# Two-block transformer layer on one core: filler moved within a head pair's inverse, a key scaling moved from ScalarE to VectorE, a weight split placed later

## What was changed

Three edits. In the opening, the split of the fifth weight unit stands behind the end of the first projection tile, no longer ahead of the norm. In `inverse`, the room behind `xm` goes from 1.4 to 0.3 and that behind `sb` from 0.9 to 2.0. The scaling of the keys, `kf = ta * ka + oka`, is a `tensor_scalar` of VectorE in `cumulate`, right behind the scan, and no longer an activation of ScalarE behind the exponents.

```diff
@@ make_plan, opening
-    splits(5)
     run(first_norm)
     state["held"] = held = []
     for n, g in enumerate(firsts):
         run(g)
         if n:
             shift(held[n - 1])
+        else:
+            splits(5)
     splits(6)
@@ inverse
         two("xm", p)
-        yield 1.4
+        yield 0.3
         two("sb", p)
-        yield 0.9
+        yield 2.0
         two("na", p)
         yield 0.7
@@ vector_program
         def cumulate(p):
             w.wait_ge(S["sgp"], p + 1)
             e.tensor_tensor_scan(sg[:], c("scan"), sg[:], 0.0, ALU.mult, ALU.add).then_inc(S["cum"])
+            w.wait_ge(S["tap"], p + 1)
+            w.wait_ge(S["setup"], 1)
+            w.wait_ge(S["sk"], p)
+            w.wait_ge(S["kn"], p)
+            e.tensor_scalar(kf[:], ta[:], v("ka", p), oka[:, p:p + 1], ALU.mult, ALU.add).then_inc(S["kf0"])
@@ scalar_program
-        def keys(p):
-
-            w.wait_ge(S["tap"], p + 1)
-            w.wait_ge(S["setup"], 1)
-            w.wait_ge(S["sk"], p)
-            w.wait_ge(S["kn"], p)
-            e.activation(kf[:], ta[:], ACT.Identity, scale=v("ka", p), bias=oka[:, p:p + 1]).then_inc(S["kf0"])
-
...
-                 "ta": rate, "exps": exponents, "kf": keys, "sq": key_square, "na": by_heads("na", lambda q: GA[q], slice(64, 128), "yo1"),
+                 "ta": rate, "exps": exponents, "sq": key_square, "na": by_heads("na", lambda q: GA[q], slice(64, 128), "yo1"),
```

## What the kernel has to compute

```python
def rwkv7_time_mix(h, w_in, mu, w0, w2, a0, a2, g2, k_k, k_a, r_k, lnx_g, lnx_b):
    proj = h @ w_in
    slab = token_shift(proj[..., :RWKV_COLS], mu)
    r, k, v, wd, ad, gd = jnp.split(slab, [...], axis=-1)
    log_w = -jax.nn.softplus(-(w0 + jnp.tanh(wd) @ w2)) - 0.5
    decay = jnp.exp(-jnp.exp(log_w.astype(jnp.float32)))
    a = jax.nn.sigmoid(a0 + ad @ a2)
    g = jax.nn.sigmoid(gd) @ g2
    kk = heads(k * k_k)
    kk = kk / jnp.maximum(jnp.sqrt(jnp.sum(jnp.square(kk), axis=-1, keepdims=True)), 1e-12)
    k = k * (1.0 + (a - 1.0) * k_a)
    y = delta_rule_scan(r_h, heads(decay), k_h, v_h, -kk, kk * a_h)
    ...
    bonus = (jnp.sum(r_h * k_h * r_k, axis=-1, keepdims=True) * v_h)
    return (y + bonus) * g, q_mem
```

## Baseline

| | before |
|---|---|
| median of three executions | 1522.81 us (1518.95 to 1523.15) |
| the profiled execution | 1518.95 us, span 1517.2 us |
| TensorE (PE) busy | 1462.2 us, 96% |
| VectorE (DVE) busy | 800.4 us, 53% |
| ScalarE (ACT) busy | 552.7 us, 36% |
| GpSimd (POOL) busy | 239.4 us, 16% |
| TensorE's share of the chain that ended last | 82% |
| TensorE busy, 22 to 38 us (opening) | 16.00 of 16 us |
| TensorE busy, 90 to 155 us | 60.62 of 65 us |
| TensorE busy, 155 to 205 us | 46.47 of 50 us |
| TensorE busy, 350 to 1517 us | 1148.37 of 1167 us |

### Profiler output for the unedited kernel

One profiled execution on the slowest core, in us unless ns is written; L12 is line 12 of the kernel. 1 busy time (PEld: TensorE's weight loads), 2 busy tenths in 40 slices (PEclk: granted clock), 3 DMA queues, 4 the chain that ended last, 5 costly groups with the idle time before them and its releaser, 6 DMA issues.

```text
span 1517.2 us, 26650 instructions
## 1 busy us (share of the span) xinstructions
PE 1462.2 (96%) x11374; PEld 1156.8 (76%) x11374; DVE 800.4 (53%) x1261; ACT 552.7 (36%) x942; POOL 239.4 (16%) x166
## 2 busy tenths in 40 slices
PE   7999999979999999999999999999999999999999
PEld 6867777756788888888788766767777888888887
DVE  5655566664564444535644358577554443443343
ACT  7444434363422221312442256545333221222221
POOL 0233333201200000000110012222322210220120
PEclk9999999999999999999999999999999999999999
DMA  8311011011223232333233133311222333323223
GB/s 323 112 30 44 30 30 44 23 52 58 70 87 108 84 108 87 98 97 97 84 97 96 58 107 96 94 56 53 83 92 89 97 97 98 97 85 109 84 88 107
DMA packets 39334, 130.89 MB, mean 86 GB/s; under 512 B 4272, under 2 KB 5296, under 8 KB 39216
## 3 DMA queue, kind: packets, MB, share of 16 engines
q1 hardware_dynamic: 39216, 129.18, 26.9%
HBM read 127.07 MB, written 2.10 MB: 85 GB/s over the span
## 4 chain that ended last, share of the span: by engine, by line
PE 82%; DVE 8%; ACT 4%; issue 3%; POOL 0%; POOLq 0%; ACTq 0%; DVEq 0%
PE bank L1047 79%; PE bank L1447 1%; DVE Wlo L1643 1%; ACT Whi L2090 1%; DVE qa L1754 1%; DVE z L1680 0%; DVE Xi L1886 0%; DVE qa L1752 0%; ACT Hhi L2171 0%; PE bank L1161 0%; DVE X L1725 0%; ACT kbr L2337 0%; ACT slab L2306 0%; PE bank L1237 0%; ACT tmpb L2205 0%
## 5 line engine op out<-in xcount | busy, mean ns | idle before, releaser
L1047 PE MATMUL bank<-Hhi,Whi 128*128 128x512 f32 x912 | 375.8, 412 | 11.6 <-DVE Wlo L1643 8.4
L1047 PE MATMUL bank<-Hhi,Wlo 128*128 128x512 f32 x912 | 360.9, 396 | 0.0
L1047 PE MATMUL bank<-Hlo,Whi 128*128 128x512 f32 x912 | 357.6, 392 | 0.0
L1047 PE MATMUL bank<-Uhi,Whi 128*128 128x512 f32 x736 | 290.9, 395 | 8.1 <-POOL Wlo L2418 3.1
L1047 PE MATMUL bank<-Uhi,Wlo 128*128 128x512 f32 x736 | 287.2, 390 | 0.0
L1047 PE MATMUL bank<-Ulo,Whi 128*128 128x512 f32 x736 | 287.0, 390 | 0.0
L2090 ACT CAST Whi<-Wraw 128x1024 fp32r<-128x1024 f32 (+1 forms) x216 | 222.9, 1036 | 164.2 <-PE bank L1047 148.2
L1643 DVE TENSOR_TENSOR Wlo<-Wraw,Whi 128x1024 fp32r<-128x1024 f32 (+1 forms) x175 | 224.2, 1282 | 98.9 <-ACT Whi L2090 98.8
L1047 PEld LDWEIGHTS bank<-Hhi,Whi 128*128 128x128 f32 x912 | 171.5, 188 | 66.0 <-issue 12.3
L1047 PEld LDWEIGHTS bank<-Hlo,Whi 128*128 128x128 f32 x912 | 171.9, 188 | 42.1
L1047 PEld LDWEIGHTS bank<-Hhi,Wlo 128*128 128x128 f32 x912 | 172.0, 189 | 34.0 <-issue 1.2
(11 more groups left out here) (292 smaller groups left out, 1571.8 us busy)
## 6 DMA issues: line engine op xcount, KB each, us to landing
Wraw<-in_wts SPq DMA_DIRECT2D x208, 512.0 KB, 3.5
bA<-in_biasA SPq DMA_DIRECT2D x12, 256.0 KB, 2.8
Wraw<-in_wts SPq DMA_DIRECT2D x8, 384.0 KB, 3.2
x<-in_xT SPq DMA_DIRECT2D x8, 256.0 KB, 4.4
x_rows<-in_xN SPq DMA_DIRECT2D x2, 1024.0 KB, 8.3
X<-in_xT SPq DMA_DIRECT2D x2, 1024.0 KB, 7.2
out<-X SPq DMA_DIRECT2D x8, 256.0 KB, 2.1
bB<-in_biasB SPq DMA_DIRECT2D x4, 384.0 KB, 3.1
```

The lines of the kernel that those rows point to most:

```text
L1047: return e.matmul(o, lhsT, rhs, start=start, stop=stop, skip_group_check=True)
```

## Measured

The kernel now needs 0.66% more time.

The changed kernel took 1530.84 us (median of four, 1529.5 to 1532.1) against 1521.03 us before (1518.95 to 1523.15): a ratio of 1.0066, 95% interval 1.0049 to 1.0084, so 10 us slower.

A forecast was written before the change was run, and what follows sets the result against it. The prediction took TensorE to bound the kernel, 1462.2 us busy of a 1517.2 us span. It took 1522.8 us less about 1.3 for filler, scaling and opening together: 1521.5 us, range 1515.5 to 1526.

The forecast's parts named there:

- the filler: Six head pairs, around the second score product: moving filler behind it wins 0.03 us a pair, at most 1.5 us in all.
- the opening: Fifth weight split moved behind the first projection tile: evictions about 1.2 us sooner, TensorE busy throughout, under 0.5 us.
- the key scaling's term: Six head pairs: scaling moves from ScalarE to VectorE, idle 0.72 us there; next stage doesn't wait for it; 0 to 0.5 us.
- The strongest way to slower: Scaling delays the inverse 0.8 us in six pairs, late split starves TensorE a microsecond or two: 1529 us; slower 0.10.

## Review

### Why the prediction was wrong

The forecast was 1521.5 us (1515.5 to 1526), no difference of note. The measured time is 1530.84 us, 0.66% slower (interval 0.49 to 0.84%). The forecast took about 1.3 us off a start of 1522.8 us, the median of three executions; the median of four is 1521.03 us. It doesn't say how the 1.3 us come out of its terms (at most 1.5 us for the filler, 0 to 0.5 for the scaling, under 0.5 for the opening); the middles of all three, each as a gain, would give it.

**The main cause is the key scaling on VectorE, which is held up by GpSimd's weight split.** In four of six head pairs it takes 2.52 us where it takes 0.52 in another pair, and ends 0.28 us after the split. With the scaling alone moved the kernel was 0.52% slower (0.33 to 0.70%); with all of the change but the scaling 0.12% (0.02 to 0.23%); with the scaling still on VectorE but issued before GpSimd's split began, it took 0.54 us in every pair and the kernel was again at 0.11% (-0.01 to 0.23%). Each held scaling delays the next level of the inverse (Xi) and the state step behind it, and TensorE stands still for 1.5 us, four times, 6.0 us in all. The Trainium skill states the mechanism (SBUF — State Buffer, Who interferes with whom): VectorE and GpSimd share a pair of SBUF ports, and a copy or `tensor_scalar` in a two-port mode and a GpSimd instruction shut each other out, the first to start keeping the pair. By that rule, the trace agrees in who is held: with VectorE first, at 90.27 against 90.39 us, the scaling took 0.52 us, and GpSimd's split took 2.63 us where the kernel before has 2.38 for it. The Trainium skill has the second blocked fully; here the held scaling ended 0.28 us after GpSimd, less than its own 0.52 us, so some of its time had passed before. That a port is what they share, no run here shows.

**The step that failed: the key scaling's term.** The prediction put it at 0 to 0.5 us, since VectorE was idle for 0.72 us before its next product there and the next stage doesn't wait for the scaled keys. Alone it measured 0.52%, about 8 us. Two things were missing.

- The duration. No row was taken for an SBUF-to-SBUF operation of VectorE beside a running GpSimd. One was in the trace of before, a copy that takes 0.43 us elsewhere:

```profile
145.43 2.38 POOL L2418 TENSOR_TENSOR Wlo<-Wraw,Whi 128x1024 fp32r<-128x1024 f32 x1 [8.33 <-ACT Whi L2090]
...
146.42 1.67 DVE L1680 COPY z<-st 128x512 f32<-128x512 f32 x1
```

  The split ends at 147.81, the copy at 148.09: the same 0.28 us behind it. The scaling was to stand at about 133.1 us in that trace, inside this one:

```profile
132.38 2.93 POOL L2418 TENSOR_TENSOR Wlo<-Wraw,Whi 128x1024 fp32r<-128x1024 f32 x1 [2.39 <-ACT Whi L2090]
```

  Its end at 135.31 plus 0.28 is 135.6 us, where Xi, VectorE's next product, had started at 133.86: 1.7 us late, against stops of 1.5 us measured.

- The consumer. I asked whether the next stage waits for the scaled keys. It doesn't; what suffers is what stands behind the scaling in VectorE's order.

**The clock beside it.** In the changed kernel and in the one with the scaling alone, one of the 1.5 us stops was followed by matmuls of 0.63 us in place of 0.39, at a granted clock of 0.83 over ten us, and that pair was 1.4 us longer than its neighbours. This isn't shown to be the scaling's doing: the kernel before has such a stretch behind a 1.79 us stop at 259.65 us, and the one with the late split alone has two. The four held scalings cost 1.56 us each from stop to stop, 6.2 us; the ratios with and without the scaling differ by 0.54%, 8.2 us. The mean granted clock of all runs was 0.994 in the changed kernel and 0.995 with the scaling alone, against 0.996 before and without the scaling; a thousandth of it is about 1.5 us (an estimate, a thousandth of the time), so the 2 us left over may be such stretches. What sets them off stays open.

**The strongest way to slower was named, with its sizes and its reason wrong.** It had the scaling hold up the inverse by 0.8 us in six pairs and the late split cost a microsecond or two, 1529 us. That the scaling holds up the inverse was right; the price was 1.56 us in four pairs, and what made it long was GpSimd, which this way doesn't mention. It was held for unlikely (0.10) since VectorE's idle time was read without looking at GpSimd's row beside it. That 1529 us comes near 1530.84 is in part luck: 4.8 us stood for 6.2, and the clock was in no sum.

**The opening: wrong in sign.** The prediction had the fifth unit's split, moved behind the first projection tile, bring VectorE's evictions forward, and counted under 0.5 us since TensorE is busy all through that stretch. That took a busy engine for one with slack. It was busy because the split came early enough. With the split alone moved, the first eviction did come 0.9 us sooner (29.16 in place of 30.07 us), but in the changed kernel both halves of the split came late: ScalarE's began at 32.59 us in place of 27.84, VectorE's ended at 34.89 us, and TensorE, done with the first four tiles, waited 1.74 us. The late split alone costs 0.20% (0.10 to 0.30%), 3.0 us, 1.7 us of which are this stop; in its profiled execution, 2.8 us longer than that of before, the rest is one stretch more at the lower clock (1.6 us), less 0.6 us that came back in the last pair.

**The filler: its price right, its stops not.** The forecast was that TensorE reaches the transposing product at the same moment, with the same work done, and that the stop's end is set by VectorE's chain of masks, so that moving filler across the second score product wins nearly nothing. Alone it measured 1.0001 (0.9990 to 1.0012). VectorE does set the end; but TensorE reached it later, and the stops shrank from 1.79 to 1.30 us, with the pairs following each other only 0.1 us faster. In the last pair, which the prediction didn't look at, a stop of 2.58 us came: the work from the wait for Xi near 297 us to the wait for z near 350 us took 54.3 us in the changed kernel and in the one without the scaling, and 56.3 with the filler alone (1 us of it a slow stretch of matmuls behind 340 us), against 52.9 before. So the small total holds a small gain and a small loss.

**The sum, and what is behind 355 us.** The three parts sum to 0.73% (0.52, 0.20 and 0.01) against 0.66% measured, within their intervals. Behind 355 us, where no edit acts, the profile of after is 2 us longer than that of before. The granted clock shows where: it is 0.83 from 400 to 410 and from 905 to 915 us in the changed kernel, and in the kernel before only from 1015 to 1025 us; ten us at 0.83 are 1.7 us lost. The kernel without the scaling and the filler alone have two such stretches as well and take 1125.8 and 1126.0 us for the same matmuls; before, with one, takes 1124.4, and the late split alone, with one, 1124.6. So I don't count these 2 us as the change's.

### What to carry to other kernels

Before an elementwise operation is moved to VectorE, look at what GpSimd does at that moment: an idle VectorE isn't a free one if the operation reads and writes SBUF only, as a copy or `tensor_scalar`, while GpSimd is at work. Look in the trace of before for the same kind of operation with a maximum several times its minimum, and see where it ended. Issuing it before GpSimd starts is as good as moving it back: here the scaling 2.5 us earlier measured 0.11% above before, and the scaling back on ScalarE 0.12%. A stop that gets shorter is a win only if what it delays begins earlier: measure from stop to stop. And a fully busy TensorE says nothing of how late its next weights may come. Before a slow stretch of matmuls is charged to a change, look for one in the kernel before.

### What the runs showed that I had not expected

- A `tensor_scalar` of 128x512 in fp32 took 2.52 us beside a GpSimd instruction that had started 0.68 us before it, and 0.52 us when it started 0.12 us ahead. Operations of VectorE with a PSUM operand were not held: in the kernel before, Xi, which reads a PSUM bank, starts at 133.86 beside the split of 132.38 to 135.31 and does its two products in 0.76 us; behind the split, in the changed kernel, it takes 0.74.
- Stops of 1.5 to 1.8 us in TensorE can be followed by a few matmuls at the lower clock (0.63 against 0.39 us), while stops of the same length in other pairs are not. This comes in the kernel before (behind the stop at 259.65 us) as in the changed one (behind that at 138.75).
